# Activation halves side by side, a product begun in two banks, and a closing norm taken block by block

**Profiler page.** One profiled execution on the slowest core, in us unless ns is written; L12 is line 12 of the kernel. 1 busy time (PEld: TensorE's weight loads), 2 busy tenths in 40 slices (PEclk: granted clock), 3 DMA queues, 4 the chain that ended last, 5 costly groups with the idle time before them and its releaser, 6 DMA issues.

```text
span 2564.0 us, 33282 instructions
## 1 busy us (share of the span) xinstructions
PE 2431.6 (95%) x12628; PEld 2030.8 (79%) x12628; DVE 1510.9 (59%) x2650; ACT 1269.0 (49%) x2313; POOL 17.8 (1%) x37
## 2 busy tenths in 40 slices
PE   7999999999999999998799889899999999999997
PEld 7676688778777899877687878788888888888886
DVE  4554465656555655975476665665566665665554
ACT  5543455665454544646255242555555555554443
POOL 1000000000000000000000000000000000000000
PEclk9999999999999999999699998999999999999999
DMA  6444365555335566654254231555566666666564
GB/s 196 141 140 122 115 187 204 151 164 172 109 98 174 155 181 180 197 153 127 81 164 131 75 104 61 193 197 181 177 188 184 187 188 183 188 188 207 188 192 153
DMA packets 247499, 408.74 MB, mean 159 GB/s; under 512 B 30112, under 2 KB 62928, under 8 KB 246704
## 3 DMA queue, kind: packets, MB, share of 16 engines
q1 hardware_dynamic: 243008, 392.15, 50.4%
q0 software_dynamic: 3072, 10.06, 1.1%
q10 hardware_dynamic: 1264, 4.47, 0.5%
HBM read 400.33 MB, written 6.29 MB: 159 GB/s over the span
## 4 chain that ended last, share of the span: by engine, by line
PE 48%; DVE 3%; ACT 1%; issue 1%; DVEq 0%; ACTq 0%
PE banks L302 13%; PE banks L316 7%; PE banks L318 7%; PE banks L317 7%; PE banks L303 7%; PE banks L1608 1%; DVE weights_low L282 1%; PE banks L1906 1%; PE banks L1898 1%; PE banks L1905 1%; PE banks L738 0%; ACT weights_high L279 0%; PE banks L1938 0%; PE banks L578 0%; PE banks L1664 0%
## 5 line engine op out<-in xcount | busy, mean ns | idle before, releaser
L282 DVE TENSOR_TENSOR weights_low<-weight_ring,weights_high 128x512 fp32r<-128x512 f32 (+1 forms) x1512 | 1004.9, 675 | 864.5 <-ACT weights_high L279 834.9
L279 ACT CAST weights_high<-weight_ring 128x512 fp32r<-128x512 f32 (+1 forms) x1512 | 910.4, 609 | 1098.7 <-PE banks L318 717.5
L316 PE MATMUL banks<-weights_high,hidden_T 128*128 128x512 f32 x1504 | 612.7, 407 | 20.1 <-DVE weights_low L282 14.7
L318 PE MATMUL banks<-weights_high,hidden_T 128*128 128x512 f32 x1504 | 591.4, 393 | 0.0
L317 PE MATMUL banks<-weights_low,hidden_T 128*128 128x512 f32 x1504 | 591.3, 393 | 0.0
L302 PE MATMUL banks<-hidden_T,weights_high 128*128 128x512 f32 x1408 | 497.8, 399 | 2.7 <-issue 2.7
L303 PE MATMUL banks<-hidden_T,weights_low 128*128 128x256 f32 x1408 | 395.4, 281 | 0.0
L316 PEld LDWEIGHTS banks<-weights_high,hidden_T 128*128 128x128 f32 x1504 | 285.7, 190 | 97.5 <-issue 24.3
L318 PEld LDWEIGHTS banks<-weights_high,hidden_T 128*128 128x128 f32 x1504 | 285.3, 190 | 62.0
L317 PEld LDWEIGHTS banks<-weights_low,hidden_T 128*128 128x128 f32 x1504 | 286.2, 190 | 56.9 <-issue 2.6
L302 PEld LDWEIGHTS banks<-hidden_T,weights_high 128*128 128x128 f32 x1408 | 264.6, 188 | 69.0 <-issue 3.1
(11 more groups left out here) (380 smaller groups left out, 2108.5 us busy)
## 6 DMA issues: line engine op xcount, KB each, us to landing
weight_ring<-in_w_in SPq DMA_DIRECT2D x168, 512.0 KB, 3.6
weight_ring<-in_w_gla_in SPq DMA_DIRECT2D x96, 512.0 KB, 3.8
weight_ring<-in_w_gate SPq DMA_DIRECT2D x88, 512.0 KB, 3.6
weight_ring<-in_w_ffn_up SPq DMA_DIRECT2D x88, 512.0 KB, 3.6
weight_ring<-in_w_down SPq DMA_DIRECT2D x88, 512.0 KB, 3.9
weight_ring<-in_w_mla_in SPq DMA_DIRECT2D x48, 512.0 KB, 3.7
weight_ring<-in_w_gla_out SPq DMA_DIRECT2D x32, 512.0 KB, 4.1
weight_ring<-in_w_mla_out SPq DMA_DIRECT2D x32, 512.0 KB, 4.2
```

What stands on the lines that cost most here:

```text
L279: nc.scalar.copy(hi, raw).then_inc(high_ready, 1)
L282: nc.vector.tensor_tensor(lo, raw, hi.bitcast(F32), ALU.subtract).then_inc(low_ready, 1)
L316: pe.matmul(out, ahi[:, ts_], hi, start=(k == 0), stop=False)
L318: last = pe.matmul(out, alo[:, ts_], hi, start=False, stop=(k == kt - 1))
```

**Starting point.**

| what | before |
|---|---|
| time, median of 3 | 2563.24 us (2559.82 to 2568.73) |
| time of the profiled execution | 2565.84 us |
| its span | 2564.0 us |
| granted clock, mean | 0.971 |
| PE busy | 2431.6 us (95%) |
| DVE busy | 1510.9 us (59%) |
| ACT busy | 1269.0 us (49%) |

**Computes.**

```python
def rms_norm(x, g, eps=NORM_EPS):
    xf = x.astype(jnp.float32)
    y = xf * lax.rsqrt(jnp.mean(xf * xf, axis=-1, keepdims=True) + eps)
    return (y * g.astype(jnp.float32)).astype(x.dtype)
...
        x = x + mixed @ w_o[l]
        h2 = rms_norm_2(x, norm2_w[l])
        x = x + (jax.nn.silu(h2 @ w_ffn_gate[l]) * (h2 @ w_ffn_up[l])) @ w_ffn_down[l]
    return rms_norm_2(x, norm_f_w)
```

**Modification.**

`hidden_T` holds, for each of the 16 tiles, the high and the low half next to each other, and the 512-column read is one run. The first chunk of the gate product does its first three tiles for two of its four banks before it waits for the last eviction of the product ahead, and then for the other two banks. In the last chunk of the down product the last four tiles are done for the first token tile, then for the second. The closing norm multiplies each chunk by the gain as it comes, finishes the first token tile before the second, and splits the last scaling between ScalarE and VectorE, each output row leaving in two transfers. A Sqrt on a constant is issued by ScalarE after the third chunk.

```diff
@@ -89,8 +89,8 @@
 
 
 
-        with nc.sbuf_tensor("hidden_T", [P, 2, KD, S], F32R) as hidden_T:
-            HT = (hidden_T[:, 0], hidden_T[:, 1])
+        with nc.sbuf_tensor("hidden_T", [P, KD, 2, S], F32R) as hidden_T:
+            HT = (hidden_T[:, :, 0, :], hidden_T[:, :, 1, :])
         spare = sb("spare", [P, 2 * KD * S])
         ring = sb("weight_ring", [P, SLOTS, SLOT_K, W])
         w_high = sb("weights_high", [P, PARTS, W], F32R)
@@ -287,6 +287,32 @@
                     self.split(eng, 0, 0, k)
                     next(side, None)
 
+            def multiply_half(self, pe, n, k, b, t):
+
+                _, kt, _, _, width, acts, _ = self.chunks[n]
+                _, q = self.place_of(n, k)
+                pe.wait_ge(low_ready, q + 1)
+                hi, lo = w_high[:, q % PARTS, 0:width], w_low[:, q % PARTS, 0:width]
+                ahi, alo = (a[:, t * P:(t + 1) * P] for a in acts(k))
+                out = ps[:, b + t, 0:width]
+                pe.matmul(out, ahi, hi, start=(k == 0), stop=False)
+                pe.matmul(out, ahi, lo, start=False, stop=False)
+                return pe.matmul(out, alo, hi, start=False, stop=(k == kt - 1))
+
+            def multiply_apart(self, pe, n, k, fs):
+
+                _, kt, _, _, width, acts, _ = self.chunks[n]
+                _, q = self.place_of(n, k)
+                pe.wait_ge(low_ready, q + 1)
+                hi, lo = w_high[:, q % PARTS, :], w_low[:, q % PARTS, :]
+                ahi, both = acts(k)
+                for f in fs:
+                    out = ps[:, self.banks(n)[f], :]
+                    c = slice(f * P, (f + 1) * P)
+                    pe.matmul(out, hi[:, c], both, start=(k == 0), stop=False, skip_group_check=True)
+                    last = pe.matmul(out[:, 0:S], lo[:, c], ahi, start=False, stop=(k == kt - 1), skip_group_check=True)
+                return last
+
             def multiply(self, pe, i, n, k, b):
 
                 _, kt, _, _, width, acts, turned = self.chunks[n]
@@ -296,11 +322,7 @@
                 hi, lo = w_high[:, q % PARTS, 0:width], w_low[:, q % PARTS, 0:width]
                 ahi, alo = acts(k)
                 if turned == HALVES_APART:
-                    for f in range(width // P):
-                        out = ps[:, b[f], :]
-                        fs = slice(f * P, (f + 1) * P)
-                        pe.matmul(out, hi[:, fs], alo, start=(k == 0), stop=False, skip_group_check=True)
-                        last = pe.matmul(out[:, 0:S], lo[:, fs], ahi, start=False, stop=(k == kt - 1), skip_group_check=True)
+                    last = self.multiply_apart(pe, n, k, range(width // P))
                 elif turned:
                     for f in range(0, width, P):
                         fs = slice(f, min(f + P, width))
@@ -358,7 +380,7 @@
                         body_of(0, n, 2 * (c % 2)).then_inc(chunk_evicted[c % 2], 1)
                 return fill
 
-            def tensor(self, pe, before=None):
+            def tensor(self, pe, before=None, first_half=None):
 
                 def body(i):
                     c = self.chunk0
@@ -374,10 +396,26 @@
                                 acts(ring[:, u % SLOTS, :, :], k0, b).then_inc(native_used, 1)
                             c += 1
                             continue
-                        for k in range(kt):
+                        by_halves = PARTS if first_half is not None and n + 1 == len(self.chunks) else 0
+                        ahead = 3 if turned == HALVES_APART and n == 0 else 0
+                        for k in range(ahead):
+                            before(n, k)
+                            self.multiply_apart(pe, n, k, (0, 1))
+                        if ahead:
+                            pe.wait_ge(chunk_evicted[(c - 1) % 2], (c - 1) // 2 + 1)
+                        for k in range(ahead):
+                            self.multiply_apart(pe, n, k, (2, 3)).then_inc(split_used, 1)
+                        for k in range(ahead, kt - by_halves):
                             if before is not None and isinstance(i, int) and i == 0:
                                 before(n, k)
                             self.multiply(pe, i, n, k, b)
+                        for t in range(NT if by_halves else 0):
+                            for k in range(kt - by_halves, kt):
+                                last = self.multiply_half(pe, n, k, b, t)
+                                if t == NT - 1:
+                                    last.then_inc(split_used, 1)
+                                elif k == kt - 1:
+                                    last.then_inc(first_half, 1)
                         c += 1
                 self.over(pe, body)
 
@@ -447,7 +485,7 @@
             return slice(off + i * step, off + i * step + n) if isinstance(i, int) else ds(i * step + off, n)
 
         def hidden_halves(k):
-            return HT[0][:, k, :], hidden_T[:, :, k, :]
+            return HT[0][:, k, :], hidden_T[:, k, :, :].rearrange("p a n -> p (a n)")
 
         def hidden(k):
             return HT[0][:, k, :], HT[1][:, k, :]
...
@@ -2329,8 +2366,7 @@
         def ffn_tensor(pe):
 
             def before(n, k):
-                if (n, k) == (0, 2):
-                    prod_o.wait_chunk(pe, 3)
+                if (n, k) == (0, 3):
                     for g in range(AHEAD, KD // 2):
                         turn3.turn_group(pe, g)
                 if (n, k) == (0, 12):
@@ -2338,8 +2374,6 @@
                     for t in range(NT):
                         last = pe.matmul(ps[:, 7, t * P:(t + 1) * P], ones, scale_diag[:, t, :], start=True, stop=True)
                     last.then_inc(row_made, 1)
-                if (n, k) == (0, 0):
-                    prod_o.wait_chunk(pe, 3)
                 if (n, k) == (1, 0):
                     pe.wait_ge(row_ready, 1)
                 if n == 0:
@@ -2349,7 +2383,7 @@
         def ffn_side_scalar(turns):
 
             pace = Pace()
-            yield from pace.to(1)
+            yield from pace.to(2)
             yield from pace.run(turns)
             yield from pace.run(norm3.scalar_steps(), 2)
             yield from pace.to(12)
...
@@ -2556,9 +2590,85 @@
 
         for stage in (norm0, turn0, turn_go, post0, norm1, joint1.turn, norm_q, norm_kv, turn_cq, turn_ckv, turn_kr,
                       qr_turned, turn_mo, post1, norm2, joint2.turn, turn_nab, turn_n, turn_cp, turn_o,
-                      turn_mix, norm3, turn3, postf):
+                      turn_mix, norm3, turn3):
             stage.place()
 
+
+        first_done, final_added, final_sums = sem("down_first_half_done"), sem("final_added"), sem("final_squares")
+        final_root, final_inverse = sem("final_inverse"), sem("final_rooted")
+        y_out = view(spare, 0, NT, D)
+        D2 = D // 2
+
+        def down_scalar(side):
+
+            act = nc.scalar
+
+            def body(i, n, b):
+                if n + 1 == len(prod_down.chunks):
+                    return None
+                prod_down.wait_chunk(act, n)
+                for t in range(NT):
+                    Sc(act.activation(square_junk, X[:, t, n * W:(n + 1) * W], ACT.Square, accum_out=sums[:, t, n:n + 1]))
+                if n + 2 == len(prod_down.chunks):
+                    Sc(act.activation(stat[:, 60:61], ident[:, 0:1], ACT.Sqrt))
+                return None
+            prod_down.run(act, range(len(prod_down.chunks) - 1), body, None, side)
+            for t in range(NT):
+                act.wait_ge(final_added, t + 1)
+                Sc(act.activation(square_junk, X[:, t, D - W:D], ACT.Square, accum_out=sums[:, t, D // W - 1:D // W]))
+                act.sem_inc(final_sums, 1)
+                act.wait_ge(final_root, t + 1)
+                Sc(act.activation(stat_x[:, t:t + 1], stat_x[:, t:t + 1], ACT.Sqrt))
+                act.sem_inc(final_inverse, 1)
+                act.activation(y_out[:, t, 0:D2], y_out[:, t, 0:D2], ACT.Copy, scale=stat_x[:, t:t + 1]).then_inc(out_ready[0], 1)
+
+        def down_vector(side):
+
+            v = nc.vector
+
+            def add(n, t, b):
+                c = slice(n * W, (n + 1) * W)
+                return v.scalar_tensor_tensor(out=X[:, t, c], in0=ps[:, b + t, :], scalar=stat_3[:, t:t + 1], in1=X[:, t, c],
+                                              op0=ALU.mult, op1=ALU.add)
+
+            def gain(n, t):
+                c = slice(n * W, (n + 1) * W)
+                V(v.tensor_tensor(y_out[:, t, c], X[:, t, c], gain_f[:, c], ALU.mult))
+
+            def body(i, n, b):
+                if n + 1 == len(prod_down.chunks):
+                    return None
+                if n == 0:
+                    v.wait_ge(s_row[2], 16)
+                c = prod_down.chunk0 + n
+                for t in range(NT):
+                    V(add(n, t, b))
+                v.sem_inc(chunk_evicted[c % 2], 1)
+                for t in range(NT):
+                    gain(n, t)
+                return None
```

(47 more changed lines are left out.)

**Effect.** The edit hardly moved the run time (-0.18%).

| what | before | after |
|---|---|---|
| time, median of 18 runs each | 2563.36 us | 2560.03 us |
| time of the profiled execution | 2565.84 us | 2562.48 us |
| its span | 2564.0 us | 2560.9 us |
| PE busy | 2431.6 us | 2432.3 us |

The ratio is 0.9982, with a 95% interval of 0.9973 to 0.9990. The kernel became faster by 2.6 to 6.9 us, against the forecast 17 us, and the time lies above the forecast range.

What follows compares the result with a forecast made beforehand. The prediction took TensorE to bound the kernel where the change acts, with VectorE and ScalarE holding it only at two seams. 2563.2 - 11 (layout) - 2 (early start) - 5 (end) + 0.5 (down product) gave about 2546 us, range 2538 to 2559.

Steps and rivals of the forecast that it cites:

- The layout: Gate and up products: reading activations in one run saves 9 ns on each of 1408 matmuls; 11 us booked, more likely than not.
- the alternation of shapes: Gate and up products: alternating with the 256-column matmul costs the 9 ns, so the layout gains nothing; no separate chance given.
- The early start of the gate product: Before the gate product: six matmul pairs put ahead of the residual wait remove about 2 us of 2.68 us TensorE idle time.
- The down product: Down product: the earlier table load and the added gain passes may cost TensorE 0.5 us.
- the two seams: Before the gate product and at the end: the only places where VectorE and ScalarE hold the chain; 7 us gained there.
- The end: After the last matmul: first token tile done earlier, table load moved ahead, last passes halved between two engines; 5 us less.
- The way to a slower time: Products reading hidden_T: neighbouring halves cost 6 ns on each of 4512 matmuls, 27 us, giving 2583 us; slower had chance 0.03.

Runs made afterwards that it cites:

- the new end alone: The full change without the new layout and without the early start of the gate product; 2562.17 us, ratio 0.9997 to the kernel before.

**Why the prediction was wrong.**

The main cause of the measured outcome: the kernel gained 3.3 us and not 17, because the largest forecast term, the new layout of the activations, brought nothing that can be measured, while the new end gave the 5.0 us forecast, the early start of the gate product gave 1.1 us instead of 2, and the down product took 2.3 us back. From the second gate/up chunk to the down product both kernels took 474.88 us, where the forecast had nearly all of its 11 us.

**The layout (forecast -11 us, measured 0): the step that failed.** The prediction read 399 ns for a 512-column matmul of the gate and up products, against 390 ns in the down product, as the price of reading two far runs of 256 columns. The difference is real, but it is not the layout's. In those products TensorE's stream of alternating 512- and 256-column matmuls falls into one of two steady steps, 346.7 or 353.3 ns a pair, mostly with 391 ns for each 512-column matmul in the former, and with 395 to 403 in the latter. With an idle stretch of 1.5 us forced ahead of each of 21 chunks, both steps came under both layouts, the short one in 7 chunks under the new layout and in 10 under the old, and each chunk kept its own. Within a step the two layouts agree to 0.1 ns a pair. With the layout alone the kernel took 2562.8 us against 2563.2 (ratio 0.9993, 0.9979 to 1.0007), an interval that leaves room for 5 us of gain and not for 11. Two profiled executions of it showed one step each, 465.92 and 474.88 us for the same work. The prediction compared one step of the stream with another kind of product. It had named the alternation of shapes as the rival and priced it at nothing gained, which came nearer; but alternation as such is no fixed cost either, since with the wide matmuls grouped ahead of the narrow ones the pair's share was 350.8 ns in its one profiled execution, between the two steps. What makes the steps was not found.

The Trainium skill, "TensorE: Matmul & The Clock Gate", section "Back-to-back issue gap", gives 518 cycles for 512 columns and 262 for 256 as the gap of an isolated matmul, and says that for large ones a stream takes less; an estimate from the two figures is 325 ns for a pair at 2.4 GHz. No execution here reached even that, with 346.7 ns at best, and the measurement decides.

**The early start of the gate product (forecast -2 us, measured -1.1 us): a wait left out.** The mechanism was right as far as it went: the idle time in front fell from 2.68 to 0.53 us, and TensorE stood 2.1 us ahead from the fourth tile of weights to the twelfth. What was left out is the norm's diagonal matrix, which TensorE needs at the thirteenth tile. TensorE waited 0.67 us for it, and the distance from the twelfth tile's start to the thirteenth's rose from 1.78 to 2.71 us. The traces put this down to the order in which the other engines' work is issued, and not to the late residual: the change itself moved the norm's steps one weight tile later on ScalarE and VectorE, so that the diagonal came behind eleven weight tiles instead of ten, and the eleventh can be made only when TensorE has used up an earlier one. No run kept the old order with the early start, so this cause is read from the traces and not tested.

**The down product (forecast +0.5 us, measured +2.3 us): a term mis-sized.** The prediction priced the earlier table load and the added gain passes at 0.5 us without a row for how long ScalarE may be away, and began with the statement that ScalarE and VectorE hold up TensorE at the two seams alone, although the page of before shows 0.8 us in which the down product's matmuls waited for VectorE. At a chunk's end TensorE has four tiles, 5.4 us, and already waited before: the distance between two matmul starts there was 0.66 us instead of 0.23. So there was no slack, and the table load of 1.28 us with its Sqrt came through nearly whole: 2.43 us. With the Sqrt moved behind ScalarE's last weight cast, and nothing else changed, the distance was 0.92 us, the down product took 241.6 us instead of 243.2, and the kernel 2556.6 us (ratio to the kernel before 0.9963, 0.9944 to 0.9982). That is 3.4 us under the 2560.0 us of the full change, of which this stage explains 1.5. The rest, 0.26 us at each of three boundaries, came mostly from an add that now reports to ScalarE later.

The Trainium skill, "ScalarE: Activation LUTs", section "What ACT_TABLE_LOAD costs", gives about 1283 ns for the load; the trace agrees with 1.28 us. It adds a drain of about 1380 ns, for 2.66 us in total; here the casts behind the load were delayed by 1.5 us, load and Sqrt together.

**The end (forecast -5 us, measured -5.0 us): right.** From the last matmul's start to the end of the span it is 9.35 us instead of 14.35, the same in the profiled execution of the new end alone. The second token tile's add did start later behind the last matmul, by 0.6 us where 1 was forecast.

**The way to a slower time**, longer matmuls in the other products through neighbouring halves, did not come: the three lines of 512-column matmuls on those activations show 393 to 407 ns before and 394 to 408 ns after.

What stays open is what chooses the step, and how often each occurs in runs without a profile. Of the seven profiled executions that have neither forced idle time nor regrouped matmuls, four under the new layout and three under the old, one showed the short step over these products, under the new layout; that is too few to say whether the layout changes the odds. The ten runs with the layout alone spread over 2557 to 2567 us and the 27 of the kernel before beside them over 2557 to 2573 us. A change of step is worth 9 us, so it may be part of that spread; that was not shown run by run.

**What to carry to other kernels.**

A difference of 2% in the mean duration of one matmul group is no evidence for a cause until two executions of the same kernel, or two stretches of one, are seen to agree on it; forcing the stream to restart many times in one execution showed it here with one run of each layout. A table load belongs where ScalarE idles for longer than the load, not merely early: look for the engine's slack at that place, which is the number of tiles in hand less what already fails to fit. When work is pulled ahead of a wait, look for the next thing that TensorE waits for, and for where the other engines issue it: what stands a tile later in their order can take back part of the gain.

**What the runs showed of the hardware.**

- The stream of 512- and 256-column fp32r matmuls at a granted clock of 1.0 has two steady steps, 346.7 ns (230.0 + 116.7, in four chunks about 231.7 + 115.0) and 353.3 ns (about 236 + 117) a pair. Each lasted through every undisturbed stretch, up to 466 and 475 us, and changed only behind idle time or other matmuls in between. In the run with the Sqrt moved, the tiles ahead of the wait for the diagonal ran at 347 ns a pair and those behind it at 353.
- The clock after an idle stretch differs between executions of the same work. Behind the 2.68 us ahead of the gate product the clock stayed at 1.0 in five profiled executions and fell to 0.5 in two; in one of the two, the repeat of the kernel before, the first chunk took 26.80 us instead of 23.95 us. Behind the idle 2.04 us of the down product it fell in one of three, which cost 1.6 us. With the early start of the gate product, 0.53 us idle, it fell in none of three, and behind the forced idle stretches of 1.5 to 1.6 us in none of 42. Removing the idle time may so also take away a cost of 2.85 us that only some executions pay; three executions against seven are too few to show it.
